# Store of the token rows, first-block semaphores and the place of stream loads in a two-layer decoder trunk

**Profile.** One profiled execution on the slowest core, in us unless ns is written; L12 is line 12 of the kernel. 1 busy time (PEld: TensorE's weight loads), 2 busy tenths in 40 slices (PEclk: granted clock), 3 DMA queues, 4 the chain that ended last, 5 costly groups with the idle time before them and its releaser, 6 DMA issues.

```text
span 1378.7 us, 28607 instructions
## 1 busy us (share of the span) xinstructions
PE 1274.0 (92%) x12158; PEld 1006.3 (73%) x12158; DVE 832.4 (60%) x1887; ACT 415.8 (30%) x688; POOL 402.6 (29%) x189
## 2 busy tenths in 40 slices
PE   4999999998899999999999969995799999999995
PEld 2799889888789998997999968894354545455453
DVE  2499999385354444334999984776054644266346
ACT  3433474452333333234334734533100000000001
POOL 0299879600000000001899995000100000000000
PEclk9999999999999999999999999997799999999997
DMA  9776533535287775541544335278299999999971
GB/s 384 296 285 258 185 105 124 175 112 224 90 320 260 258 261 202 170 148 49 172 145 147 107 104 172 90 268 331 107 408 421 423 422 420 421 420 406 396 328 39
DMA packets 54248, 332.68 MB, mean 241 GB/s; under 512 B 6544, under 2 KB 8208, under 8 KB 36592
## 3 DMA queue, kind: packets, MB, share of 16 engines
q1 hardware_dynamic: 52928, 327.67, 61.9%
q0 software_dynamic: 1200, 3.28, 0.7%
HBM read 325.80 MB, written 5.13 MB: 240 GB/s over the span
## 4 chain that ended last, share of the span: by engine, by line
PE 63%; DVE 17%; DMA 9%; POOL 6%; ACT 2%; issue 2%; SPq 1%; DVEq 0%; POOLq 0%; ACTq 0%
PE ps L926 15%; PE ps L652 11%; PE ps L654 10%; PE ps L653 10%; PE ps L955 7%; DVE ps L1332 6%; POOL wlo L567 3%; DMA gbuf<-in_moe 3%; PE ps L696 3%; DMA raw<-in_stream 2%; DMA ada<-in_ada 2%; PE ps L719 2%; PE ps L917 2%; DVE wlo L1260 2%; POOL prod L587 2%
## 5 line engine op out<-in xcount | busy, mean ns | idle before, releaser
L652 PE MATMUL ps<-xn_hi,whi 128*128 128x320 f32 x1168 | 371.8, 318 | 23.7 <-POOL wlo L567 14.8
L654 PE MATMUL ps<-xn_hi,wlo 128*128 128x320 f32 x1168 | 363.5, 311 | 0.0
L653 PE MATMUL ps<-xn_lo,whi 128*128 128x320 f32 x1168 | 363.4, 311 | 0.0
L567 POOL TENSOR_TENSOR wlo<-raw,whi 128x1024 fp32r<-128x1024 f32 x100 | 263.2, 2653 | 89.4 <-ACT whi L990 89.2
L990 ACT ACTIVATE whi<-raw 128x1024 fp32r<-128x1024 f32 x192 | 201.9, 1058 | 206.6 <-PE ps L654 119.3
L652 PEld LDWEIGHTS ps<-xn_hi,whi 128*128 128x128 f32 x1168 | 222.0, 190 | 35.2 <-POOL wlo L567 17.8
L653 PEld LDWEIGHTS ps<-xn_lo,whi 128*128 128x128 f32 x1168 | 222.0, 190 | 1.0
L654 PEld LDWEIGHTS ps<-xn_hi,wlo 128*128 128x128 f32 x1168 | 221.7, 190 | 0.0
L1260 DVE TENSOR_TENSOR wlo<-raw,whi 128x1024 fp32r<-128x1024 f32 x92 | 112.1, 1222 | 153.5 <-ACT whi L990 153.5
L1332 DVE SCALAR_TENSOR_TENSOR ps<-upad,cols,ps 128x256 f32<-128x256 f32 x464 | 185.9, 481 | 0.0
L926 PE MATMUL ps<-gbuf,xg 128*32 128x352 f32 x1536 | 120.4, 470 | 13.7 <-DVE xg L1718 10.1
(11 more groups left out here) (274 smaller groups left out, 1642.9 us busy)
## 6 DMA issues: line engine op xcount, KB each, us to landing
raw<-in_stream SPq DMA_DIRECT2D x210, 512.0 KB, 4.1
gbuf<-in_moe SPq DMA_DIRECT2D x36, 1408.0 KB, 14.8
dbuf<-in_moe SPq DMA_DIRECT2D x36, 1408.0 KB, 15.2
ubuf<-in_moe SPq DMA_DIRECT2D x36, 1408.0 KB, 16.9
ada<-in_ada SPq DMA_DIRECT2D x24, 2048.0 KB, 8.0
out_cc<-packed SPq DMA_DIRECT2D x2, 1080.0 KB, 9.2
wrg<-in_wrg SPq DMA_DIRECT2D x2, 1024.0 KB, 20.9
cc_stage<-in_cc SPq DMA_DIRECT2D x2, 960.0 KB, 7.5
```

The costliest lines, as they stand in the source:

```text
L567: e.tensor_tensor(wlo[:, s, :], raw[:, s, :], whi[:, s, :].bitcast(F32), ALU.subtract).then_inc(lo_pool, 1)
L652: e.matmul(out, w[0], x2[0], start=start, stop=False)
L653: e.matmul(out, w[0], x2[1], start=False, stop=False)
L654: return e.matmul(out, w[1], x2[0], start=False, stop=stop)
```

**Old kernel.**

| what | before |
|---|---|
| time, median of 3 runs | 1380.58 us (1379.63 to 1383.35) |
| profiled execution, its span | 1378.7 us |
| TensorE matmul busy | 1274.0 us (92%) |
| VectorE busy | 832.4 us (60%) |
| ScalarE busy, GpSimd busy | 415.8 us, 402.6 us |
| GB/s moved in slices 29 to 39 of 40 | 408 421 423 422 420 421 420 406 396 328 39 |
| chunk of the stream, 512 KB: issue to landing | 4.1 us (median of 210) |
| slice of modulation, 2 MB: issue to landing | 8.0 us (median of 24) |
| token rows, last store of three (256 KB): issue to landing | 17.1 us |
| gathers of the first block: issue to landing | 2.8 us (median of 3) |
| gathers of the next blocks, in 915 to 1100 us | 6.8 us (median of 10) |

**Reference program.**

```python
for l in range(DEPTH):
    mod = silu(c) @ ada_w[l] + ada_b[l]          # shift, scale and gate, twice
    sh1, sc1, g1, sh2, sc2, g2 = split(mod)
    hn = rmsnorm(x, norm1_g[l]) * (1 + sc1) + sh1
    xr, yr, ga, gb, gate_a, gate_b = split(hn @ w_in[l])
    ya = (gelu(yr) * rg_lru(conv4(xr))) @ w_branch_a[l]
    yb = silu(layernorm(conv31(ga * sigmoid(gb)))) @ w_branch_b[l] + b_branch_b[l]
    m = sigmoid(gate_a) * ya + sigmoid(gate_b) * yb
    x = x + (1 + g1) * (m @ w_out[l])
    hn2 = rmsnorm(x, norm2_g[l]) * (1 + sc2) + sh2
    f = swiglu(hn2) if l == 0 else moe_swiglu(hn2)   # dense; top 2 of 8 experts
    x = x + (1 + g2) * f
y = rmsnorm(x, final_norm_g)
```

**Patch.** Three things. The three stores of `hn_tok` go from SyncE's queue, where they stood behind the first expert's weights, to ScalarE's queue, each right after the copies that make its rows. The gathers of the first block raise one semaphore for each of its three groups, and VectorE turns each group when it has landed, where it waited for all three. On SyncE's queue chunks WO+4 and WO+5 are loaded ahead of the first modulation slice of layer 1, WO+6 and WO+7 ahead of `wrg`, and GU+4 to GU+7 ahead of the second slice; the third slice then follows the second with no chunk between.

```diff
@@ -336,6 +336,7 @@
         now_ready = sem("now_ready")
         now_seen = sem("now_seen")
         picked_landed = sem("picked_landed")
+        picked_first = [sem(f"picked_first{g}") for g in range(NG)]
         xs_ready = sem("xs_ready")
         gsil_ready = sem("gsil_ready")
         hT_ready = sem("hT_ready")
@@ -473,19 +474,22 @@
                 e.dma_start(cc_o[l], packed[:]).then_inc(out_done, 16)
 
             store_states(0)
-            load(BB, WO + 4)
+            load(BB, WO + 6)
             e.wait_ge(out_done, STORES)
             e.wait_ge(m_ready, NT)
             e.dma_start(adas[1][0][:], ada[NSLICE]).then_inc(ada_landed[0], 16)
+            load(WO + 6, GU)
             e.wait_ge(rg_done, 2 * NT)
             e.dma_start(wrg[:], wrg_d[1]).then_inc(wrg_in, 16)
-            load(WO + 4, GU + 4)
+            load(GU, GU + 6)
             e.wait_ge(norm_ready, 2 * NT)
             e.wait_ge(chunk_done, GU + 2)
+            load(GU + 6, GU + 8)
             e.dma_start(adas[1][1][:], ada[NSLICE + 1]).then_inc(ada_landed[1], 16)
             for g in range(5):
                 for h in range(2):
-                    load(GU + 4 + 8 * g + 4 * h, GU + 8 + 8 * g + 4 * h)
+                    if g or h:
+                        load(GU + 4 + 8 * g + 4 * h, GU + 8 + 8 * g + 4 * h)
                     e.wait_ge(ada_rows, g * 2 + (NSLICE + h + 1))
                     e.dma_start(adas[1][h][:], ada[g * 2 + (NSLICE + h + 2)]).then_inc(ada_landed[h], 16)
             c1 = C_LAYER[1]
@@ -521,10 +525,6 @@
             fetch_down(0)
             e.wait_ge(stat_done, 8)
             fetch_up(0)
-            for t, m in enumerate(TT):
-                e.wait_ge(hn_part, 2 * t + 2)
-                e.dma_start(rows_d[t * 4 * P:(t * P + m) * 4, :].rearrange("(p j) d -> p (j d)", j=4), hn_tok[0:m, t, :]
-                            ).then_inc(rows_out, 16)
             e.wait_ge(routed, 1)
 
             def fetch(at_, done):
@@ -627,18 +627,19 @@
             e.wait_ge(r_pe, 5)
             e.memset(acc[:], 0.0).then_inc(acc_zero, 1)
 
-            def pick(n, groups, lines=now):
+            def pick(n, groups, lines=now, landed=(picked_landed,) * NG):
 
                 e.wait_ge(now_ready, n + 1)
                 e.sem_inc(now_seen, 1)
                 for g in range(groups):
                     e.indirect_dma_start(out=picked[:, g, :], out_offset=None, in_=rows_d[:, :],
                                          in_offset=bass.IndirectOffsetOnAxis(ap=lines[:, g:g + 1], axis=0)
-                                         ).then_inc(picked_landed, 16)
+                                         ).then_inc(landed[g], 16)
 
             e.wait_ge(rows_out, 48)
-            for n, (kind, _) in enumerate(HEAD):
-                pick(n, WIDTH[kind], now if n else source[:, HEAD_SRC[0]:HEAD_SRC[0] + NG])
+            pick(0, NG, source[:, HEAD_SRC[0]:HEAD_SRC[0] + NG], picked_first)
+            for n in range(1, len(HEAD)):
+                pick(n, WIDTH[HEAD[n][0]])
             e.wait_ge(routed, 1)
             nbig = e.value_load(nbi[0:1, 0:1], min_val=NE - NLAST, max_val=NBLK)
             with e.Fori(BIGS, nbig) as b:
@@ -1216,6 +1217,9 @@
                     e.activation(hn_tok[0:m, t, :].rearrange("p (j k c) -> p k j c", j=4, c=32)[:, 4 * h:4 * h + 4],
                                  ps[2 + 2 * t + h][0:m, :].rearrange("p (k j c) -> p k j c", j=4, c=32), ACT.Copy
                                  ).then_inc(hn_part, 1)
+                e.wait_ge(hn_part, 2 * t + 2)
+                e.dma_start(rows_d[t * 4 * P:(t * P + m) * 4, :].rearrange("(p j) d -> p (j d)", j=4), hn_tok[0:m, t, :]
+                            ).then_inc(rows_out, 16)
             e.wait_ge(routed, 1)
             nbig = e.value_load(nbi[0:1, 0:1], min_val=NE - NLAST, max_val=NBLK)
             e.wait_ge(r_pe, 7)
@@ -1722,7 +1726,9 @@
                 e.wait_ge(xs_ready, seen)
                 e.tensor_copy(now[:, 0:groups], source[:, bass.ds(at_, groups)]).then_inc(now_ready, 1)
 
-            tokens(48, NG)
+            for g in range(NG):
+                e.wait_ge(picked_first[g], 16)
+                e.transpose(xg[:, g, :, :].rearrange("p k s -> p (k s)"), picked[:, g, :]).then_inc(xs_ready, 1)
 
             def add(n, h):
 
@@ -1768,7 +1774,7 @@
                     add(n, 0)
                 hidden(groups, made, before)
                 if more:
-                    tokens(before * 16 + 16 * (groups + more[1]), more[1])
+                    tokens(before * 16 + 16 * (groups + more[1] - NG), more[1])
                 if past:
                     add(n, 1)
                 weights(src, groups, made + groups)
```

**Predicted.** The prediction took the path setting the end to be bounded by TensorE's waits for split chunks, slow matmuls behind them and late token rows: 7.3 + 3.5 + 5.5 = 16.3 us, giving 1364.3 us, range 1359 to 1370.

**Effect.** Run time went down by 1.1%.

The kernel took 1365.85 us (median of 4 runs, 1364.18 to 1367.79) against 1380.37 us before: a ratio of 0.9894, with a 95% interval of 0.9877 to 0.9911, so 12 to 17 us less. The span of the profiled execution went from 1378.7 to 1362.2 us. So gains are read as distances inside one trace, or as shifts against this mark.

A forecast was written before the change was run, and what follows sets the result against it.

The forecast's parts named there:

- third term: Start of the expert stage: token rows land near 965 us and TensorE starts near 972.5 us, 5.5 us earlier.
- TensorE's two waits go, 7.3 us: Layer's stream loads: chunks loaded ahead of the modulation slices are split before TensorE asks, so both waits vanish, 7.3 us.
- The slow matmuls behind the waits go too, 3.5 us: After each wait matmuls go at 0.27 us instead of 0.15; without the waits that goes too, together 3.5 us.
- The feared price: Chunks GU+8 on, behind two slices, stall TensorE for as long as saved; with late rows, 1380 us (within 0.3%: 0.04).
- The expert stage starts 5.5 us earlier: Rows on ScalarE's queue and a semaphore per group let TensorE start near 972.5 us, against 977.89 us for the first product.
- the rival, a store that is slow by itself: Rival in the held-back up weights experiment: writing 1.3 MB takes 12 to 15 us whatever is beside it; time 1366 us or more.
- An earlier start moves the end by as much: Expert stage runs at 420 GB/s and starts its next fetch when gate products end, so the 5.5 us move the end.
- the first two: First two terms: TensorE's waits for split chunks, 7.3 us, and the slower matmuls behind them, 3.5 us.

**Why the prediction was right, and where its third term was wrong.**

The main cause of the measured 14.5 us is the order of the loads on SyncE's queue. With that part alone the kernel took 1368.64 us against 1381.02 (ratio 0.9915, interval 0.9897 to 0.9934), some 12 of the 14.5 us. The other two parts gave 1 to 4 us each when each was done alone (1377.63 us with the stores on ScalarE's queue, 1378.09 with the semaphores, against 1381.02). The three add up to 18.7 us, more than the whole change gave; each interval is 3 to 5 us wide, so this shows nothing about the parts together.

**TensorE's two waits go, 7.3 us: right.** The prediction said that chunks WO+4, WO+5 and GU+4 to GU+7, loaded ahead of the 2 MB modulation slices, would be split before TensorE asked for them. In the trace of the kernel before, TensorE waits 7.3 us in two waits for VectorE's low parts between 310 and 400 us (5.6 and 5.7 us in the two other traces with the old order, those of the stores and of the semaphores alone); after the change, and with the load order alone, there is no such wait there. The feared price, chunks from GU+8 on late behind two slices in a row, did not come up: to 560 us TensorE waited for no chunk after the change, and from 370 to 390 us it was busy without a gap, with the DMA engines at 410 to 421 GB/s. The prediction named only the slices as what stood ahead. SyncE also waited 10.6 us for VectorE ahead of the first and 30.2 us for TensorE ahead of the second, and the new order takes the loads ahead of these waits as well: WO+4's load was issued at 320.34 us and is at 310.19, GU+4's at 370.44 and is at 355.80. How much is due to the wait and how much to the bytes of the slice was not tried.

**The slow matmuls behind the waits go too, 3.5 us: right in size, not as a rule for each wait.** In the trace before, matmuls that followed one another every 0.15 us did so every 0.27 us after each of the two waits; from 330 to 340 us the granted clock was 0.66, a mixture of its two levels (1.2 and 2.4 GHz), and after the change it was 1.00. But in the two other traces with the old order it was 1.00 from 330 to 340 us, behind the same wait, and the lower stretch lay ahead of that wait, from 320 to 325 us (0.66 and 0.67); with the load order alone there was one at that place too (0.73). Only behind the second wait was the clock low in all three traces of the old order (0.83, 0.69 and 0.76 from 380 to 390 us) and 1.00 in those of the new.

The two places together gave 6.23 + 5.76 = 12.0 us by the shift between the traces before and after, against 10.8 forecast for the waits and the clock. From a chunk that VectorE splits ahead of both places (at 298.33 us before) to a group of TensorE's matmuls behind them (at 406.58 us before) it took 108.3, 106.8 and 107.0 us in the three traces with the old order and 96.3, 99.2 and 99.2 with the new, 9.1 us less on the mean. Two of the old ones are of executions shorter than the median of their kernel (1376.1 us against 1377.6, 1373.8 against 1378.1), so this may be low; the forecast lies between the two figures. About 1.4 us was lost again in the trace after between there and the gathers of the routed part. Of this 1.0 us lies before the start of layer 1, a stretch that took 235.2 to 235.4 us in three of the six traces and 236.4 in the others, with either order in both groups; so it does not go with the change.

**The expert stage starts 5.5 us earlier: right in direction, too large, and right for the wrong reason.** The prediction let the stores of the token rows, on a queue of their own, land 5.8 us earlier than before, and counted 7.5 us from there to the first product, since it charged the gathers a longer time beside the weights. Neither happened. The last store took 15.3 us from issue to landing, against 17.1 before, and the gathers came 1.3 us sooner after their indices were made (9.43 us instead of 10.70). What holds the rows up is the first expert's weights in flight beside them: the rows' bytes got about a fifth of the rate (1.3 MB of the 7.3 MB that moved, at 397 GB/s, in the 18.3 us from the first store's issue to the last landing), and were done when nearly all the bytes were done (13 GB/s in the 2.7 us from 957.0 us on). With the up weights held back until the rows had landed, the same stores took 3 us, and the kernel 1361.14 us instead of 1365.85. That settles sharing against the rival, a store that is slow by itself.

The Trainium skill says in "DMA: Bandwidth & Descriptors", section "Issuing engines are not separate DMA queues", that DMAs started by different engines run on the same 16 DMA engines and interleave; its section "Queues, rings and completion order" adds that each DMA engine takes turns between queues by whole packets of several descriptors. The trace agrees with the first: 15.3 us beside the weights, 2.9 us without. The second would fit the share of the stores, whose rows of 4 KB got well under half of the rate beside weights with rows of 11 KB; what a turn holds was not measured here.

The rest of the term came from the semaphores. The three gathers are issued about 1.3 us apart and landed in 2.8 us each, beside little other traffic (62 GB/s from 957.5 to 964 us). With a semaphore per group alone the first product started 3.66 us after the first gather instead of 6.23. From the landing of the rows to the first product it was 7.1 us before and is 4.5, where the prediction had 7.5. Both parts together moved the first product from 16.93 to 13.05 us behind the indices, 3.9 us instead of 5.5: the rows came 4.5 us less early than forecast and the product 3.0 us sooner behind them, two errors of which one hid much of the other.

**An earlier start moves the end by as much: right.** From the first expert product to the end of the span it was 400.8 us before, 400.2 us after, 400.0 us with the load order alone, 400.2 us with the up weights held back, 399.0 us with the stores alone and 399.8 us with the semaphores alone.

The sum by the traces before and after is 12.0 - 1.4 + 3.9 = 14.5 us; the median times differ by 14.5 us. That they agree to the tenth is luck: the two profiled spans differ by 16.5 us, of which 1.35 us lie ahead of anything that was changed and 0.6 us behind the first expert product. Against the same sum the forecast of 16.3 us has 1.6 us too much in its third term and 1.2 us too little in the first two, and does not have the 1.4 us that were lost on the way.

**What to carry to other kernels.**

A large transfer at the head of a shared queue, and a wait that the issuing engine stands in ahead of it, cost what the engine behind the next small transfer waits, and can cost the clock for a while after; put the small transfers that feed the engine next ahead of both, as far as the ring allows. Moving a small transfer to another engine's queue takes it out of the line, not out of the traffic: while a queue of weights fills the DMA engines it may land almost as late as before. The second queue alone gave 1 to 4 us here; holding those weights back for a moment gave a further 4.7 us. A semaphore per piece pays where pieces are issued one after another and the consumer takes them one by one.

**What the runs showed of the hardware that was not expected.**

A store of 256 KB from SBUF to DRAM took 2.9 us with little beside it and 15.3 us beside 1.4 MB weight loads on another queue, five times as long. Gathers slowed less beside such loads: 7.2 us instead of 2.8.

Where TensorE's clock is low can differ between traces with the same loads: with the old load order the lower stretch of the first place lay behind the wait for a split chunk in one trace (0.51 from 335 to 340 us) and ahead of it in two (0.66 and 0.67 from 320 to 325 us). Why was not tried.
